# A decoder layer: the sample's ties summed before the last Q chunk, the list of its keys made earlier, and the last block's mask cut into steps between the first attention pairs

**Trace summary.** The page is one execution under the profiler, slowest core; times in us unless marked ns, Lnnn a source line. Parts: engine busy times, 40 slices in busy tenths (PEclk is TensorE's granted clock), DMA queues, the critical chain, the costliest instruction groups (busy, mean ns, idle before and its releaser), DMA issues.

```text
span 1562.4 us, 26182 instructions
## 1 busy us (share of the span) xinstructions
PE 1503.9 (96%) x9681; PEld 1388.8 (89%) x9681; DVE 925.2 (59%) x2173; ACT 561.3 (36%) x1131; POOL 605.4 (39%) x535
## 2 busy tenths in 40 slices
PE   6998999899989999998999999999999999999997
PEld 5874799569966678998998999999999999999997
DVE  5427987869987764324459555555455454555546
ACT  4325476132226653223236231422413224132233
POOL 4112393443444212111116553734627346264350
PEclk9999999999989999999999999999999999999999
DMA  7364111243100013220112110201102112021002
GB/s 220 104 184 185 35 30 28 68 136 122 41 14 2 2 42 108 85 66 28 32 50 82 55 55 27 81 27 54 54 27 81 40 40 69 12 81 54 27 9 114
DMA packets 101494, 100.30 MB, mean 64 GB/s; under 512 B 18278, under 2 KB 91638, under 8 KB 100893
## 3 DMA queue, kind: packets, MB, share of 16 engines
q1 hardware_dynamic: 93607, 88.14, 17.8%
q0 software_dynamic: 2688, 8.39, 1.7%
q10 hardware_dynamic: 5118, 2.69, 0.6%
HBM read 86.75 MB, written 12.68 MB: 64 GB/s over the span
## 4 chain that ended last, share of the span: by engine, by line
PE 59%; DVE 1%; POOL 1%; issue 1%; ACT 0%; POOLq 0%; DVEq 0%
PE banks L2072 28%; PE banks L2169 16%; PE banks L109 14%; DVE yo L2646 0%; PE banks L2029 0%; PE banks L2010 0%; PE banks L2186 0%; POOL wL L2220 0%; ACT XH L2288 0%; POOL hnL_lo L2233 0%; DVE hnL_hi L2501 0%; POOL dL L2217 0%; POOL T4L L2233 0%; ACT sH L2281 0%; ACT resid L2285 0%
## 5 line engine op out<-in xcount | busy, mean ns | idle before, releaser
L2220 POOL TENSOR_TENSOR wL<-w_raw,wH 128x512 fp32r<-128x512 f32 x176 | 231.2, 1330 | 315.1 <-ACT wH L2331 313.9
L2072 PE MATMUL banks<-hnH,wH 128*128 128x344 f32 x704 | 225.8, 321 | 2.1 <-POOL wL L2220 0.8
L2072 PE MATMUL banks<-hnH,wL 128*128 128x344 f32 x704 | 224.7, 319 | 0.0
L2633 DVE TENSOR_TENSOR resid<-resid,banks 128x344 f32<-128x344 f32 x264 | 131.9, 511 | 96.9 <-PE banks L2169 96.9
L2169 PE MATMUL banks<-aH,dH 128*128 128x344 f32 x528 | 169.3, 321 | 0.0
L2169 PE MATMUL banks<-aH,dL 128*128 128x344 f32 x528 | 169.1, 320 | 0.0
L2169 PE MATMUL banks<-aL,dH 128*128 128x344 f32 x528 | 168.2, 319 | 0.0
L1529 DVE TENSOR_SCALAR_CACHE_REDUCE pta<-SC,thr 128x512 uint8<-128x512 f32 (+4 forms) x160 | 144.0, 930 | 2.3 <-POOL SC L978 0.2
L2331 ACT ACTIVATE wH<-w_raw 128x512 fp32r<-128x512 f32 x176 | 109.6, 626 | 73.3 <-PE banks L2072 40.5
L2072 PEld LDWEIGHTS banks<-hnH,wH 128*128 128x128 f32 x704 | 132.1, 188 | 3.2 <-issue 1.8
L2072 PEld LDWEIGHTS banks<-hnH,wL 128*128 128x128 f32 x704 | 132.3, 188 | 0.0
(11 more groups left out here) (422 smaller groups left out, 3699.4 us busy)
## 6 DMA issues: line engine op xcount, KB each, us to landing
w_raw<-in_w_gate_up_dram SPq DMA_DIRECT2D x22, 1024.0 KB, 5.0
d_raw<-in_w_down_dram SPq DMA_DIRECT2D x11, 1024.0 KB, 4.8
big<-in_w_in_dram SPq DMA_DIRECT2D x11, 512.0 KB, 3.8
ZL<-x_lows SPq DMA_DIRECT2D x2, 2064.0 KB, 12.6
XL<-x_lows SPq DMA_DIRECT2D x2, 2064.0 KB, 8.5
W<-in_x_prompt_dram SPq DMA_DIRECT2D x8, 512.0 KB, 5.6
x_lows<-xnL SPq DMA_DIRECT2D x8, 512.0 KB, 3.6
slab_raw<-in_w_in_dram SPq DMA_DIRECT2D x8, 512.0 KB, 3.8
```

Source lines behind the costliest of these rows:

```text
L2072: last = mm(out, W_[w][s][:, i * P:(i + 1) * P], x_of(x)(i), start=start and i == 0 and j == 0, stop=stop and i == HALF - 1 and j == 2)
L2220: gp.tensor_tensor(wL[s].rearrange("p (k n) -> p k n", k=HALF), quadrant(x, *HOME[name]), f32(wH[s]).rearrange("p (k n) -> p k n", k=HALF) ...
L2633: V.tensor_tensor(resid[:, m, chunk(DOWN_ORDER[o])], resid[:, m, chunk(DOWN_ORDER[o])], ps[:, 4 + n % 4, 0:CH], ALU.add).then_inc(y_done, 1)
```

**Starting point.**

- time, median of 3 runs: 1556.02 us (1554.37 to 1559.13)
- the profiled execution's own time: 1564.1 us
- span of its profile: 1562.4 us
- TensorE busy (PE): 1503.9 us, 96% of the span
- VectorE busy (DVE): 925.2 us, 59%
- GpSimd busy (POOL): 605.4 us, 39%
- ScalarE busy (ACT): 561.3 us, 36%

**Task.**

```python
def indexer_select(qi, wi, ki, q_pos, k_pos, n_top):
    s = jnp.einsum('bqhd,bld->bqhl', qi.astype(jnp.float32), ki.astype(jnp.float32)) * IDX_DIM ** -0.5
    w = wi.astype(jnp.float32) * IDX_HEADS ** -0.5
    score = jnp.einsum('bqh,bqhl->bql', w, jax.nn.relu(s))
    score = jnp.where((k_pos[None, :] <= q_pos[:, None])[None], score, -jnp.inf)
    return lax.top_k(score, n_top)[1]

def attend(q, k_sel, v_sel, sel_pos, q_pos, rel_bias):
    ...
    logits = jnp.einsum('bqcgd,bqkcd->bqcgk', qg, k_sel).astype(jnp.float32) * HEAD_DIM ** -0.5
    ...
    probs = jax.nn.softmax(jnp.where(valid, logits + bias, -jnp.inf), axis=-1)
    out = jnp.einsum('bqcgk,bqkcd->bqcgd', probs.astype(v_sel.dtype), v_sel)
    return out.reshape(B, Q, ATTN_WIDTH)
```

**Modification.** On TensorE, `sum_sample_ties` moves ahead of Q chunk 23, `sum_lanes` ahead of the pooling products, `turn_ranks` behind their first group and `own_key_logits` behind their third; `list_keys` moves from before pool projection chunk 4 to before chunk 1. On VectorE, the mask of block 5 moves ahead of the wait for the sample's logits. The five steps of block 7's mask leave the place ahead of the attention and are put behind pairs 1, 3, 5, 7 and 9.

```diff
@@ -695,6 +695,9 @@
                     if x == 5:
                         pe.wait_ge(bias_row, NBUCKETS)
                         tr(ps[:, 7, 0:32], R[0:32, P - 1:2 * P - 1], ident[0:32, 0:32]).then_inc(sm_made, 1)
+                    if x == 23:
+                        pe.wait_ge(stT_evac, 1)
+                        sum_sample_ties()
                     slab_chunk(x)
                     if x == 0:
                         join_sample_heads()
@@ -725,9 +728,8 @@
                     tr(ps[:, 6, 0:P], rank, ident[:, :])
                     mm(ps[:, 6, P:P + NB], near_rank.rearrange("p x r -> p (x r)"), fold16[:, :], start=True, stop=True).then_inc(sm_made, 1)
 
-                pe.wait_ge(stT_evac, 1)
+                sum_lanes()
                 pe.wait_ge(uT_evac, 1)
-                sum_sample_ties()
                 pe.wait_ge(poolw_in, 16)
                 pe.wait_ge(pooled, NG)
                 pe.wait_ge(uq_evac, 24)
@@ -737,11 +739,10 @@
                         if n >= 4:
                             pe.wait_ge(ap_evac, n - 3)
                         mm(ps[:, n % 4, 0:CH], poolw[:, g, :], Dp[:, g, c * CH:(c + 1) * CH], start=True, stop=True).then_inc(ap_ready, 1)
-                    if g == 1:
-                        sum_lanes()
+                    if g == 0:
+                        turn_ranks()
+                    if g == 2:
                         own_key_logits()
-
-                turn_ranks()
                 pe.wait_ge(ap_evac, NG * NCH)
 
                 def list_keys():
@@ -802,7 +803,7 @@
                         last = mm(ps[:, 7, 64 * g:64 * g + 64], vN[0:NB, NBLK, g * P:(g + 1) * P], new_probT, start=False, stop=True)
                     last.then_inc(sm_made, 1)
 
-                before = {4: [list_keys], 7: [begin_sample_logits],
+                before = {1: [list_keys], 7: [begin_sample_logits],
                           K_FROM + 4: [lambda: sample_logits(0)], K_FROM + 8: [lambda: sample_logits(1)], 23: [lambda: turn_probs(0)]}
                 for x in range(PROJ):
                     m, c = divmod(x, NCH)
@@ -1657,7 +1658,7 @@
                 stepped(V.scalar_tensor_tensor(next_thr[:, :], found, float(TOPK), next_thr[:, :], ALU.is_ge, ALU.mult))
                 stepped(V.tensor_scalar(found, found, float(TOPK), None, ALU.is_lt))
                 stepped(V.scalar_tensor_tensor(thrF[:, c:c + 1], thrF[:, c:c + 1], found, next_thr[:, :], ALU.mult, ALU.add))
-                for k, i in enumerate((2, 3, 4)):
+                for k, i in enumerate((2, 3, 4, 5)):
                     to_mask(k, i)
 
                 dve.wait_ge(sm_made, SM["S_ready"])
@@ -1676,7 +1677,6 @@
                                                 own_inv.unsqueeze(1).unsqueeze(3).to_broadcast([P, 8, NB, 16]), ALU.mult))
                 sample_step(V.tensor_scalar(new_prob, own_inv, E[:, TOPK:TOPK + 1], None, ALU.mult))
 
-                to_mask(3, 5)
                 dve.wait_ge(mask_ready, 4)
                 for r in range(BITS):
                     pair_round(slice(5, 7), (6, 7), r, rej_bank)
@@ -1702,9 +1702,8 @@
                         dve.wait_ge(tie_step, 5 * k + 5)
                         V.scalar_tensor_tensor(sc, late_hits[:, 0:L], FAR_LESS, late_cum[:, 0:L], ALU.mult, ALU.add).then_inc(mask_ready, 1)
 
-                for k, i in ((4, 6), (5, 7)):
-                    for step in range(5):
-                        late_mask(k, i, step)
+                for step in range(5):
+                    late_mask(4, 6, step)
                 dve.wait_ge(mask_ready, 4)
                 dve.wait_ge(merged, 3 * KD)
 
@@ -1777,6 +1776,8 @@
                                 dve.wait_ge(pv_done, n - 1)
                             w = min(4, i + 1 - 4 * q) * P
                             V.tensor_copy(probsT[n % 2][:, f, q * 512:q * 512 + w], ps[:, slot_bank(unit_slot[b]), 0:w]).then_inc(pt_evac_v, 1)
+                    if n % 2 and n < 10:
+                        late_mask(5, 7, n // 2)
                 out_block(NBLK - 1)
```

**Estimate beforehand.** The prediction took TensorE to set the time. 5 us gained at the attention's start, 2.5 lost between the pairs and 0 for the list made 2.5 to 3 us sooner: 1553.2 us, range 1549.5 to 1557.5.

**Effect.** Change in run time: +0.60%.

The change made the kernel slower. The changed kernel took 1562.97 us (median of 14 runs, 1559.55 to 1568.39), the kernel before 1554.95 us (median of 14 runs, 1552.07 to 1559.13). The ratio is 1.0060, with a 95% interval of 1.0049 to 1.0071; that is about 9.3 us of 1554.95. The two medians alone differ by 8.0 us. The changed kernel's runs fall into two groups, nine from 1559.55 to 1563.68 us and five from 1567.66 to 1568.39.

The account below looks back on a forecast made before the run.

Parts of the forecast that it names:

- The wait before the list: Before pool projection chunk 1, TensorE reaches the list's products near 277 us: a new wait of some 5 us.
- It is repaid: Later in the pool projection, TensorE's 7.05 us stand for ScalarE offsets the list's new wait: sum 0, plus or minus 1.
- The earlier ranks bring nothing: VectorE still waits for all twelve pooling products before making the one-hot tiles, so their end stays near 282.2 us.
- The attention's start: Without block 7's mask on VectorE there, TensorE's release comes 4 to 5.5 us sooner than 459.96.
- The mask's steps between the pairs: Between the first ten attention pairs, five steps of about 8.3 us cost 2 to 3 us of new waits.
- The strongest way to the other side: Mask's 8.3 us almost wholly exposed between pairs, wait before chunk 1 not repaid: about 1563 us; chance of slower 0.10.

**Why the prediction was wrong.**

I forecast 1553.2 us, that is 2.5 to 3 us sooner; the kernel got 9.3 us slower (ratio 1.0060, medians 1562.97 and 1554.95 us). The main cause is the new place of the list's products, which write the list of the sample's chosen keys. They now stand ahead of the second of the 24 chunks of the pool projection. There TensorE arrives 5.3 us before VectorE has made the one-hot tiles that the products read, and then does them at the lower clock. With the list put back alone, the rest of the change left in, the ratio to the kernel before fell from 1.0060 to 1.0017. With the list alone moved it was 1.0038.

- **The wait before the list** was foreseen: I said some 5 us, and the trace has 5.26. Its second cost was left out. At the end of the wait the granted clock had fallen, and the list's products took 6.56 us instead of 3.73. Together that is 8.1 us, so this term was mis-sized by 2.8 us.
- **"It is repaid" is the step that failed.** I set the new wait against the 7.05 us that TensorE had stood for ScalarE later in the pool projection, and put the sum at 0, plus or minus 1. In a second profile of the unchanged kernel that wait isn't there: the pool projection took 64.08 us, where the first profile had 73.44. The first profile had caught a stall that no other of the six traces has: ScalarE stood 10.77 us for what the trace calls remote. So the list cost 8.25 us in the trace and 5.9 to 6.7 us in the runs, and no later wait paid it back. The sign was on the page: the profiled execution had taken 1564.1 us, 8 us over the median of 1556.02 and above its highest run of 1559.13. A wait that most executions don't have can repay nothing.
- **"The earlier ranks bring nothing"** held. The ranks give each chosen key its place in the list. VectorE had them at 270.6 us and then waited 7.92 us for the pooling products, which end no sooner. The new order of the small products even cost 0.9 us ahead of the pool projection.
- **The attention's start** came out as said: TensorE's wait fell from 7.20 to 1.96 us, 5.2 us sooner, in the range of 4 to 5.5. It then hangs on GpSimd's biases, which took 1.40 us for two pairs, where they had taken 3.38 beside VectorE's mask.
- **The mask's steps between the pairs** were put at 2 to 3 us. The stretch from the first transposes to the end of the pairs became 6.05 us longer, so this term was mis-sized by some 3.5 us. With the two mask moves alone TensorE's waits for VectorE there grew from 0.9 to 5.8 us, and the kernel's ratio was 1.0005 [0.9992 to 1.0018]. I had read the slack from the wrong wait: 0.7 us of idle time ahead of the transposes, which I put down to ScalarE though the row names ScalarE for the first wait only. What came was waits for VectorE: of the products with the values for its copies, and of the turned reciprocals of the sums. The scan of 2.87 us stands in VectorE's queue ahead of two minima and a copy that TensorE needs, and the pairs there start only 1.8 us apart.
- **The strongest way to the other side** was given as an unrepaid wait and an exposed mask, about 1563 us, with a chance of 0.10 for slower. It is what happened, and the median was 1562.97 us. That the number fits so closely is luck, as the sizes were others: more for the list, less for the mask, and a kernel before of 1554.95 instead of 1556.02 us.

**What to carry to other kernels.**

Compare the profiled execution's own time with the timed runs before any of its waits enters a sum. Here a gap of 8 us was a stall that the timed runs didn't have, and a second profile told. An instruction moved ahead in an in-order queue gains nothing while its last wait ends no sooner; then it blocks all that stands behind it. Here TensorE stood 5.26 us and paid 2.8 us more at the lower clock that followed. Before work is cut into steps to hide it in gaps, compare the longest step with the gap: the early pairs here start 1.8 us apart, the scan takes 2.87 us, and what the start had gained they gave back.

**What the runs showed of the hardware.**

- After 5.28 us of standing, the granted TensorE clock had a mean of 0.57 over the next 6.40 us, and products of 3.73 us took 6.45.
- GpSimd's bias addition for two pairs took 3.38 to 3.83 us in the three traces that have VectorE's mask beside it, and 1.40 us in the three that don't.
- One execution of six profiled had ScalarE standing for 10.77 us on a "remote" releaser, during the gathers of keys, with GpSimd (3.18 us) and VectorE (2.71 us) standing for it in the same stretch; the other five had not. The cause stays open.
